# One block for the state space part and its gate, with recurrence rows of two output tiles in the gate

## The diff under test

- `ssm` and the gate share one block: the functions of `ssm_gate` are called at the end of each engine's queue, and semaphores stand where the barrier was (`y_out` for the last Gelu, `last_done` for the end state).
- VectorE builds the real half of the read-out table first, with the place of the imaginary half as scratch, so that it needs no mask; GpSimd now waits for it before its own half.
- ScalarE no longer waits for the last weight rows in `ssm`; it takes highs 4, 5 and 6 in the gate's first, second and fourth step. VectorE takes lows 0 to 2 after the eighth history product and low 3 in the gate.
- The recurrence rows of output tiles 0 and 1 are split in the gate's first step and multiplied in the gate: 6 matrix products ahead of the last gate product, 24 behind it, 6 behind the 16 turns. The output stage begins these tiles at row block 3, and turn 0 moves into ab 2. For this the buffers of the output stage and the table of weight parts (`wo`, 16 rows) get fixed places beside those of `ssm`, and the 16 turns write to other banks.
- The loads of the attention rows of tiles 0 and 1 move from the output stage into the block, behind the last scan (`last_h`).

```diff
-WO_FIRST, HIGHS_IN_HISTORY, LOWS_AHEAD = 4, 7, 1
+WO_FIRST, LOWS_FIRST = 4, 3
...
+def load_o(sp, t, late, n):
+    out, rows = late["out"], slice(n * P, n * P + P)
+    sp.dma_start(out["o"][:, n % 2], t["o_all"][:, rows, :].rearrange("l p e -> p l e")).then_inc(late[f"o_in_loaded{n % 2}"], 16)
+    sp.dma_start(out["gc"][:, n % 2], t["gc_own"][rows, :]).then_inc(late[f"o_in_loaded{n % 2}"], 16)
...
@@ ssm, GpSimd @@
             pool.wait_ge(stage_done, STAGE_LAG)
+            pool.wait_ge(rr_re, 3 * len(RR_RE))
             out_of_state(nc.gpsimd, pool, 1, u_dm, RR_IM, rr_im, ALU.subtract)
@@ ssm, ScalarE @@
             act.wait_ge(ya_set, 2)
-            act.wait_ge(late["wo_loaded"], 16 * (KT - WO_FIRST))
-            for k in range(WO_FIRST, HIGHS_IN_HISTORY):
-                out_weight_high(act, late, k)
@@ ssm, VectorE @@
+            out_of_state(v, v, 0, rr[:, 1].rearrange("p g c e -> p (g c e)"), RR_RE, rr_re, ALU.add)
             history(0)
             history(1)
             sample.lows(v, 0)
-            v.wait_ge(sample.q_masked, PAIRS)
-            out_of_state(v, v, 0, keep["qT_gates"], RR_RE, rr_re, ALU.add)
             sample.lows(v, 1)
...
             history(7)
+            for k in range(LOWS_FIRST):
+                out_weight_low(v, late, k)
             v.wait_ge(xi_done, 1)
@@ gate, SyncE @@
+        sp.wait_ge(last_h, 1)
+        load_o(sp, t, late, 0)
+        load_o(sp, t, late, 1)
@@ gate, TensorE @@
+        def product_ya(n, k):
+            pe.wait_ge(ya_lo, n + 1)
+            for half in range(2):
+                out, cols = late["out"]["ps"][:, n, half], slice(half * 512, half * 512 + 512)
+                pe.matmul(out, yab_hi[:, n, k], wo[:, HI_ROWS[k], cols], start=(k == 0), stop=False, skip_group_check=True)
+                pe.matmul(out, yab_lo[:, n, k], wo[:, HI_ROWS[k], cols], start=False, stop=False, skip_group_check=True)
+                pe.matmul(out, yab_hi[:, n, k], wo[:, LO_ROWS[k], cols], start=False, stop=False, skip_group_check=True)
         turn(0)
         for m in range(NP):
             if m + 1 < NP:
                 turn(m + 1)
             glu(m)
+            if m == NP - 2:
+                product_ya(0, 0)
+        product_ya(0, 1)
+        product_ya(0, 2)
+        product_ya(1, 0)
+        product_ya(1, 1)
         for n in range(CH):
             pe.wait_ge(normed, n + 1)
...
+        product_ya(1, 2)
@@ gate, ScalarE @@
             if m == 0:
                 act.activation(warm[0:rows], eps[0:rows], ACT.Sigmoid)
+                act.wait_ge(ya_normed, 2)
+                act.wait_ge(xi_done, 2)
+                for n in range(2):
+                    act.activation(yab_hi[:, n, 0:LT], ya(n), ACT.Copy).then_inc(ya_hi, 1)
+                act.wait_ge(late["wo_loaded"], 16 * (KT - WO_FIRST))
+            if m in (0, 1, 3):
+                out_weight_high(act, late, WO_FIRST + (0, 1, None, 2)[m])
             act.wait_ge(z_biased, m + 1)
...
-            for k in range(HIGHS_IN_HISTORY, KT):
-                out_weight_high(act, late, k)
+        out_weight_high(act, late, KT - 1)
@@ gate, VectorE @@
+        v.wait_ge(y_out, FOUR)
...
+        def low_ya(n):
+            v.wait_ge(ya_hi, n + 1)
+            v.tensor_tensor(yab_lo[:, n, 0:LT], ya(n), yab_hi[:, n, 0:LT].bitcast(F32), ALU.subtract).then_inc(ya_lo, 1)
-            out_weight_low(v, late, 0)
+        low_ya(0)
         for m in range(NP):
+            if m == NP - 1:
+                out_weight_low(v, late, LOWS_FIRST)
             v.wait_ge(z_done, m + 1)
...
             if m:
                 finish(m - 1)
+            else:
+                low_ya(1)
@@ project_out, TensorE @@
-                for k in range(AB):
+                for k in range(LT if n < 2 else 0, AB):
...
             project_ab(0)
             project_ab(1)
-            turn(0)
-            project_ab(2)
+            project_ab(2, 0)
             project_c(0, 1)
@@ project_out, ScalarE; VectorE's lows_ab in the same way @@
-                act.activation(yab_hi[:, j, 0:LT, 0:rows], yaT[:, :, tokens(n)], ACT.Copy)
+                if n >= 2:
+                    act.activation(yab_hi[:, j, 0:LT, 0:rows], yaT[:, :, tokens(n)], ACT.Copy)
@@ project_out, VectorE @@
             lows_ab(0)
-            for k in range(LOWS_AHEAD, AB):
+            for k in range(LOWS_FIRST + 1, AB):
                 out_weight_low(v, late, k)
```

More of the change, by code:

```diff
@@ new lines, in at, with final, ya, gate_sync @@
+    def at(x, m):
+        return x[0:rows, 2 * m:2 * m + 2]
+    def final(half, a):
+        return (ybT[:, a].rearrange("p (k c) -> p c k", c=CH)[:, 4 * half:4 * half + 4],
+                yT_ps[half][a][:, 0:4 * rows].rearrange("p (c k) -> p c k", c=4))
+    def ya(n):
+        return keep["yaT"][:, :, n * P:(n + 1) * P]
+    def gate_sync(sp):
+        sp.wait_ge(last_h, 1)
+        load_o(sp, t, late, 0)
+        load_o(sp, t, late, 1)
+        sp.wait_ge(last_done, FOUR + 1)
+        for half, (a, b) in enumerate((("ssm_re_p", "ssm_re_s"), ("ssm_im_p", "ssm_im_s"))):
+            at = slice(STATE * half, STATE * half + STATE)
+            sp.dma_start(t[a], xe[at]).then_inc(keep["ssm_stored"], 16)
+            sp.dma_start(t[b], x1[at]).then_inc(keep["ssm_stored"], 16)
+        sp.wait_ge(keep["ssm_stored"], 64)
@@ new lines, in gate_gpsimd, with gate_tensor, turn, glu @@
+    def gate_gpsimd(pool):
+        nc.gpsimd.memset(eps[:], EPS).then_inc(set_up, 1)
+    def gate_tensor(pe):
+        pe.wait_ge(glu_loaded, 48)
+        pe.wait_ge(y_out, FOUR)
+        def turn(m):
+            if m == 1:
+                pe.wait_ge(last_done, FOUR + 1)
+            if m >= 2:
+                pe.wait_ge(glT_out, m - 1)
+            for n in range(2):
+                for a in range(2):
+                    c = (2 * n + a) * P
+                    last = pe.transpose(turn_ps[m % 2][:, c:c + rows], yb[0:rows, 2 * m + n, a * P:(a + 1) * P], keep["ident"][0:rows, 0:rows])
+            last.then_inc(turned, 1)
+        def glu(m):
+            pe.wait_ge(glT_out, m + 1)
+            if m >= 2:
+                pe.wait_ge(z_biased, m - 1)
+            for n in range(2):
+                for a in range(2):
+                    last = pe.matmul(z_ps[0:rows, m % 2, n * D_SSM:(n + 1) * D_SSM], glT[:, m % 2, n, a, 0:rows], w[:, a],
+                                   start=(a == 0), stop=(a == 1), skip_group_check=True)
+            last.then_inc(z_done, 1)
+        def product_ya(n, k):
[5 more added lines that the diff above has]
+                pe.matmul(out, yab_hi[:, n, k], wo[:, LO_ROWS[k], cols], start=False, stop=False, skip_group_check=True)
+        turn(0)
+        for m in range(NP):
+            if m + 1 < NP:
+                turn(m + 1)
+            glu(m)
+            if m == NP - 2:
[4 more added lines that the diff above has]
+        product_ya(1, 1)
+        for n in range(CH):
+            pe.wait_ge(normed, n + 1)
+            for a in range(2):
+                at = (n % 4) * rows
+                pe.transpose(yT_ps[n // 4][a][:, at:at + rows], yb[0:rows, n, a * P:(a + 1) * P],
+                             keep["ident"][0:rows, 0:rows]).then_inc(yT_done, 1)
+        product_ya(1, 2)
@@ L2502 @@
+    return gate_sync, gate_gpsimd, gate_tensor, gate_scalar, gate_vector
 KTS = 13
@@ L2696, in project_out @@
         eps = f.sb("eps_o", [P, 1])
-        out_ps = f.ps("out_ps", [P, OUT_SLOTS, 2, 512])
+        f.ps("out_ps_place", [P, OUT_SLOTS, 2, 512])
+        out_ps = late["out"]["ps"]
         t_ps = f.ps("yT_ps", [P, 2, 512])
-        o_loaded = [f.sem(f"o_in_loaded{j}") for j in range(2)]
+        o_loaded = [late[f"o_in_loaded{j}"] for j in range(2)]
         x_loaded = [f.sem(f"x_in_loaded{j}") for j in range(2)]
```

254 lines of the change are left out of this document (111 added, 143 removed).

## The computation

```python
ya = ha.astype(x.dtype) * jax.nn.silu(ga)                # ha: the recurrence rg_lru
yb, s_re, s_im = s5_ssm(u, ...)                          # complex scan over tokens, read-out by C
yb = jax.nn.gelu(yb)
yb = yb * jax.nn.sigmoid(yb @ p['glu_w'] + p['glu_b'])   # the gate
yb = yb.astype(x.dtype) * jax.nn.silu(gb)
yc = combine_dilations(outs).reshape(n, t, D_ATT).astype(x.dtype) * jax.nn.silu(gc)
y = jnp.concatenate([rms_norm(ya, og[:D_LRU]),                  # 384 columns
                     rms_norm(yb, og[D_LRU:D_LRU + D_SSM]),     # 256
                     rms_norm(yc, og[D_LRU + D_SSM:])], axis=-1)  # 384
x = x + y @ p['w_out']                                   # 1024 x 1024
```

## Where the time went without the edit

| | us |
|---|---|
| median of three runs | 857.04 (853.74 to 858.97) |
| the profiled execution | 856.68 |
| its span (slowest core, number 5) | 854.9 |
| spans of the eight cores | 842.4 to 854.9 |

### Profiler output for the unedited kernel

One profiled execution on the slowest core, in us unless ns is written; L12 is line 12 of the kernel. 1 busy time (PEld: TensorE's weight loads), 2 busy tenths in 40 slices (PEclk: granted clock), 3 DMA queues, 4 the chain that ended last, 5 costly groups with the idle time before them and its releaser, 6 DMA issues. The chain is left out here.

```text
span 854.9 us, 13655 instructions; the slowest of 8 cores (842.4 to 854.9 us)
## 1 busy us (share of the span) xinstructions
PE 784.8 (92%) x5037; PEld 653.2 (76%) x5037; DVE 517.8 (61%) x1081; ACT 453.7 (53%) x887; POOL 277.9 (33%) x458
## 2 busy tenths in 40 slices
PE   4879899999999999999999899995999979985997
PEld 4879888888888888888888578763986766673883
DVE  4569788464746736647456484254765298456864
ACT  5878888274562643735625554354764233276231
POOL 0022233700378888840000000005879296000000
PEclk9989999999999999999999899996997697987999
DMA  8575443304214034042116261007689550610432
GB/s 257 184 220 183 149 148 111 115 17 139 93 55 148 26 124 130 18 148 68 42 48 181 87 144 13 27 32 195 196 261 284 170 210 17 145 46 8 140 108 107
DMA packets 50895, 102.50 MB, mean 120 GB/s; under 512 B 10618, under 2 KB 36306, under 8 KB 47866
## 3 DMA queue, kind: packets, MB, share of 16 engines
q1 hardware_dynamic: 50828, 101.63, 39.2%
HBM read 81.39 MB, written 19.62 MB: 118 GB/s over the span
## 5 line engine op out<-in xcount | busy, mean ns | idle before, releaser
L790 PE MATMUL tok_ps<-w_hi,x_hi 128*128 128x512 f32 (+2 forms) x512 | 198.7, 388 | 0.0
L791 PE MATMUL tok_ps<-w_lo,x_hi 128*128 128x512 f32 (+2 forms) x512 | 193.2, 377 | 0.0
L792 PE MATMUL tok_ps<-w_hi,x_lo 128*128 128x512 f32 (+2 forms) x512 | 192.1, 375 | 0.0
L765 PE MATMUL ch_ps<-x_hi,w_hi 128*128 128x256 f32 (+1 forms) x432 | 130.1, 301 | 11.7 <-DVE w_lo L1048 11.7
L766 PE MATMUL ch_ps<-x_lo,w_hi 128*128 128x256 f32 (+1 forms) x432 | 122.9, 284 | 0.0
L767 PE MATMUL ch_ps<-x_hi,w_lo 128*128 128x256 f32 (+1 forms) x432 | 122.8, 284 | 0.0
L942 ACT ACTIVATE z<-tok_ps,rs 128x1024 f32<-128x1024 f32 (+2 forms) x38 | 34.0, 908 | 160.2 <-PE tok_ps L792 136.0
L792 PEld LDWEIGHTS tok_ps<-w_hi,x_lo 128*128 128x128 f32 (+1 forms) x512 | 94.5, 184 | 21.8 <-issue 0.5
L791 PEld LDWEIGHTS tok_ps<-w_lo,x_hi 128*128 128x128 f32 (+1 forms) x512 | 94.6, 185 | 20.7 <-issue 0.6
L790 PEld LDWEIGHTS tok_ps<-w_hi,x_hi 128*128 128x128 f32 (+1 forms) x512 | 94.3, 184 | 20.9 <-issue 0.3
L1096 DVE SCALAR_TENSOR_TENSOR xc<-yaT_xa,few,xc 128x256 f32<-128x256 f32 x144 | 83.2, 582 | 29.4 <-ACT xc L911 24.5
(11 more groups left out here) (395 smaller groups left out, 1621.3 us busy)
## 6 DMA issues: line engine op xcount, KB each, us to landing
x_tok<-in_x_tok SPq DMA_DIRECT2D x32, 512.0 KB, 8.6
x_raw<-in_xT SPq DMA_DIRECT2D x15, 1024.0 KB, 7.1
w_ring<-in_w_hist SPq DMA_DIRECT2D x11, 384.0 KB, 4.6
s_cache<-in_w_out SPq DMA_DIRECT2D x8, 512.0 KB, 6.6
mid_v_all<-z SPq DMA_DIRECT2D x20, 192.0 KB, 2.6
mid_kT_all<-kT_stage SPq DMA_DIRECT2D x20, 192.0 KB, 6.0
v_tiles<-mid_v_all SPq DMA_DIRECT2D x20, 192.0 KB, 5.2
mid_u_hist<-z SPq DMA_DIRECT2D x28, 128.0 KB, 2.1
```

The costliest lines, as they stand in the source:

```text
L765: pe.matmul(out, w_hi[:, k, cols], xh[:, k, 0:n], start=(k == 0), stop=False)
L790: pe.matmul(out, xh, w_hi[:, k, c0:c1], start=(k == 0), stop=False)
L791: pe.matmul(out, xh, w_lo[:, k, c0:c1], start=False, stop=False)
L792: last = pe.matmul(out, xl, w_hi[:, k, c0:c1], start=False, stop=(k == KT - 1))
```

## Forecast, written ahead of the run

Chains of waits between engines bound the state space part and gate; TensorE and VectorE were even in the output stage. Terms -6.8 - 3.45 - 0.25 + 0.65 - 3.8 = -13.65 took 856.68 to 843.0 us, range 837.5 to 851.

## Measured

The kernel now needs 1.5% less time.

| | before | after |
|---|---|---|
| median, us | 855.39 (4 runs beside it, 850.99 to 858.97) | 841.79 (4 runs, 837.14 to 846.76) |
| ratio, 95% interval | | 0.9849 [0.9801, 0.9896] |
| the profiled execution, its span | 856.68, 854.9 (core 5) | 841.29, 839.5 (core 7) |

The kernel is faster by 1.5%; 843.0 us was forecast, with a range of 837.5 to 851. Some executions of any kernel run some per cent longer with a lower granted clock on some cores; the ratios here leave these out.

What follows compares the result with a forecast made beforehand.

Steps and rivals of the forecast that it cites:

- table: State space part: read-out table built first, hidden in VectorE's wait, so value products start earlier; -6.8 us.
- weight rows: State space part: the logarithm no longer waits for weight rows and splits, so the last Gelu ends earlier; -3.45 us.
- barrier: Between last Gelu and first gate turn: no barrier any more; -0.25 us.
- gate: Gate with recurrence rows: extra work hidden except six products behind the turns; +0.65 us.
- output stage: First low part earlier by 5.6 us, less 1.8 for half clock behind TensorE's new gap; net -3.8 us.
- upper end of -8.1: Table term's best case: VectorE's small operation comes in ahead of GpSimd's last part; -8.1 us.
- end of +2: Gate term's worst case: first product at full clock, ScalarE's extra work the limit, half-clock tail; +2 us.
- The table hidden (1): State space part: masks, scores and GpSimd's powers bound it, so the table's move gains nothing; 849.8 us, chance 0.10.
- full clock in the output stage (2): TensorE stays at full clock in the output stage and the table's upper end holds; 840.3 us, chance 0.16.
- the 24 products at half clock (3): Gate: the 24 products run at half clock, so it loses 6.5 us instead of 0.65; 848.9 us, chance 0.10.
- half clock throughout (4): TensorE at half clock from the gate's products until the output stage's third turn; slower, 857.6 us, chance 0.03.
- nothing but the barrier (5): Whole change: everything moved was hidden, only the dropped barrier gains; 856.4 us, chance 0.04.

Runs made afterwards that it cites:

- run 2: Changed kernel with the read-out table's real half put back between the second and third history product: ratio to before 0.9896.
- run 4: Changed kernel with the wait for the last four weight rows and highs 4 to 6 put back ahead of the first logarithm: ratio to before 0.9909.
- run 5: Changed kernel with the recurrence rows of tiles 0 and 1 split and multiplied in the output stage again: ratio to before 0.9849 (second timing).
- run 8: Run 7 with first bias addition before recurrence low part, six tail products in output stage: 0.982. Order alone, in changed kernel: last copy at 19.53 us instead of 19.95.
- run 7: Changed kernel with weight highs 4 to 7 made by GpSimd and lows 4 to 7 by VectorE ahead of the gate: ratio to before 0.9794.
- run 1: Kernel before with only the real half of the read-out table moved to the block's start: ratio to before 0.994.

## Looking back

### Why the prediction was right, and where it was not

The terms, us, each against the profiled pair (core 5 before, core 7 after) and against the means of eight cores:

| term | predicted | pair | mean |
|---|---|---|---|
| table (start of the value products) | -6.8 | -9.3 | -6.8 |
| weight rows (from there to the last Gelu) | -3.45 | -3.6 | -4.6 |
| barrier | -0.25 | -0.16 | -0.16 |
| gate | +0.65 | -0.36 | +1.5 |
| output stage | -3.8 | -4.6 | -4.2 |
| sum | -13.65 | -18.0 | -14.2 |

The pair's span shrank by 15.4 only, since core 7 after came to the state space part 2.6 us later (679.2) than core 5 before (676.6). 843.0 against 841.29 and 841.79 thus rests in part on luck: of the eight cores before, core 5 took longest for state space part and gate together (111.5 us). In the mean the sum is met within 0.6 us, but by errors that offset each other: 1.2 us too little for the weight rows, 0.9 too little for the gate's loss.

*Table: mechanism right, one step wrong.* Six operations of 8.4 us in all (8.2 forecast) at 1.22 to 1.53 us each, no gap, GpSimd's half 28.1 us after the start (29 forecast; before 35.4). The step that failed is "since VectorE's small operation still meets its last part, the rest follows GpSimd". It slipped in 0.3 us ahead of GpSimd's third operation (714.74 and 715.03), so a further 1.9 us went, and on the pair the term passed my upper end of -8.1. In the mean the term is -6.8, as forecast, but made up otherwise: GpSimd's half came 5.8 us earlier, and 0.9 is the small operation, which on half the cores of before had slipped in already. I had read one core's row as the rule.
The rule that I weighed, that VectorE and GpSimd collide when a VectorE instruction has two SBUF inputs (the Trainium skill, GPSIMD Engine Reference, Key points), was borne out: at the block's start the table takes 8.4 us, in run 2, beside GpSimd, 11.3.

*Weight rows: right on core 5, more elsewhere,* as the prediction said it would be; run 4 shows the landing's part.

*Gate: the term was too small.* The tail behind the turns was forecast at 0.65 us; the last copy ends 0.70 us ahead of the last product. What I had as hidden was not: "VectorE's two lows ... lie in its waits". The first low waits for ScalarE's split, which stands behind the sigmoid's table load, and the bias addition stands behind the low: 4.09 us after the first turn instead of 3.41 (run 5), and the last copy ends 0.57 later (19.95 and 19.38), 0.42 of which run 8 gave back. Between cores whose first gate product ran alike the gate got 0.6 to 0.9 us longer (half clock: 22.1 and 22.3 before, 22.9 to 23.0 on four cores after) or 1.3 us (full clock: 20.6 on six cores, 21.9 on three), inside my end of +2. On a fourth, core 4, it was 2.2 (22.8): four of the six products behind the turns took 0.63 us there, the half-clock tail of that end. The mean's +1.5 also holds that four cores after, but two before, had their first product at half clock; in the pair it looks shorter, as core 5 before had its first gate product at half clock (3.4 us) and core 7 after at full (1.94). The other reason that I gave for the +2 end, ScalarE's extra work, holds only for its split of the recurrence rows, which the first low waits for; by run 4 the weight splits are not the limit. That the 24 products catch up with the chain is right: the turns began at 771.50, 0.3 us after the first scaling had ended.

*Output stage: right in each step but one size.* First attention product 19.72 us after the start (19.75 forecast), gap 3.80 ("nearly 4"), half clock for 2.8 to 3.4 us on four cores and 5.5 to 6.2 on the other four, where I had 4. From there to the end 38.6 to 38.9 us on the first four, 39.8 to 40.2 on the others, against 37.6 on six cores before (38.2 on two): 1.0 to 2.5 us behind the gap, where I had 1.8. Runs 5 and 7 show the two ways out of the gap: with more for TensorE to do, it costs 3.9 us; with less for VectorE, it gains 5.4.

*Rivals.* The table hidden (1) falls by runs 1 and 2; full clock in the output stage (2) by the windows above, though the table's upper end, which that rival also needs, was reached on the pair; the 24 products at half clock (3) by the gate's granted clock of 1.00 on core 7; half clock throughout (4) by that and the full clock from 799.9 on, nothing but the barrier (5) by the result.

What stays open: why the weight rows land 2.3 us after the start of the sum of squares on one core and 6.7 on another (run 4). Before and in runs 1 and 4 every core issues the first of the four loads 10.8 to 10.9 us after the start of its value products, but the fourth between 12.9 and 15.9, and it lands another 8.5 to 11.6 us later: both its issue and its transfer vary, and no run took them apart.

### What to carry to other kernels

When a wait is removed, look up what was in its shadow: here the rows of weights took back a part of the table's gain until both were moved. A stage that two engines bound evenly gains from relieving both, and the gap that relieving one leaves costs clock as well as time. Before idle GpSimd is given work, list the VectorE operations with two SBUF inputs that will run beside it and who waits for them.

### What the runs showed of the hardware

- An operation of VectorE with both inputs in SBUF, even one of 16 x 3 elements, was held for the rest of GpSimd's table operation: 2.70 us for 16 x 3 elements, 4.49 us for 16 x 24, against 0.17 to 0.25 for 16 x 24 that got in ahead.
- Four GpSimd copies to the other format (1.2 us each) did not stop VectorE's operations of two SBUF inputs, but about doubled them: 1.29 to 2.85, 0.69 to 1.53 and 0.76 to 1.41 us (core 0 of run 7), as if each got in between two copies.
- A gap cost clock beside its own time, 1.0 to 2.5 us here: 3.0 to 3.8 us of standing still, then 2.8 to 6.2 us at a granted clock of about 0.5, in which a product takes 0.63 us instead of 0.39.
